# A hybrid encoder layer on eight cores: the order of the last keys, the last attention block, the scalings of W_out and the output projection

## The edit

It reorders the list and touches no operation. At the end of phase A, the last attention block's product with the values (po 15) and the last two transposes of attention (aT 14, 15) leave the last projection step; they now stand behind the first half of the last keys (kt 15 0) and between the last forward states (kvf 12 to 14). W_out's scalings 2 to 7 go behind kvf 14, and two more keys of phase B (E 14, bq 14) stand ahead of endA. In phase B, E goes ahead of hs (which is on ScalarE), and op ahead of kvb; op also leaves its place behind sq and rs.

```diff
-    pops = {13: (8, 6, 6, 8), 14: (4, 3, 7, 9), 15: (5, 7, 8, 9)}
+    pops = {13: (8, 6, 6, 8), 14: (4, 3, 7, 9), 15: (5, 7, 8, 6)}
...
-    assert not att
+    assert att == [("po", NT - 1), ("aT", NT - 2), ("aT", NT - 1)]
     back = order_b()
-    rest = [("kt", 15, 0), ("wo", 2), ("kvf", 12), ("wo", 3), ("kt", 15, 1), ("kvf", 13), ("wo", 4), ("kvf", 14), ("wo", 5), ("cf", 15)]
-    rest += [("wo", 6), ("wo", 7), ("endA",)]
-    while rest:
-        L += rest[:3] + back[:1]
-        rest, back = rest[3:], back[1:]
+    rest = [("kt", 15, 0), ("po", NT - 1), ("kvf", 12), ("kt", 15, 1), back[0], ("kvf", 13), ("aT", NT - 2), back[1], ("kvf", 14),
+            ("wo", 2), back[2], ("cf", 15), ("aT", NT - 1), ("wo", 3), ("wo", 4), back[3], back[4], ("wo", 5), back[5], ("wo", 6),
+            ("wo", 7), ("endA",)]
+    L, back = L + rest, back[6:]
     return L + back
...
     for n in range(NT - 1, -3, -1):
+        if n >= 0:
+            L.append(("E", n))
         if n + 2 < NT:
             L.append(("hs", n + 2))
         if n >= 0:
-            L += [("E", n), ("bq", n)]
+            L.append(("bq", n))
         if 0 <= n + 1 < NT:
             L += [("Rf", n + 1), ("Rb", n + 1)]
         if n >= 0:
             L.append(("S", n))
         if n + 2 < NT:
-            L.append(("hT", n + 2))
+            L += [("hT", n + 2), ("op", n + 2)]
         if n >= 0:
             L.append(("kvb", n))
         if n == -1:
             L.append(("fs", 1))
         if 0 <= n + 1 < NT:
             L += [("sq", n + 1), ("rs", n + 1)]
-        if n + 2 < NT:
-            L.append(("op", n + 2))
```

## What the kernel has to compute

```python
att = banded_attention(q_a, k_a, v_a, sink)            # blocks of 128, window 128, 8 heads of 64
att = rms_norm(att, g_attn_out)
h_fwd = mlstm_chunkwise(qm, km, vm, i_f, f_f)          # chunks of 128, 4 heads of 128
h_bwd = flip(mlstm_chunkwise(flip(qm), ..., flip(f_b)))
h_m = sigmoid(o_m) * rms_norm(h_fwd + h_bwd, g_mlstm_out)
mix = concatenate([att, h_m]) @ w_out
x = x + gate1 * mix
...                                                    # SwiGLU feed-forward, final norm
# inside mlstm_chunkwise, for each chunk:
kv_c = einsum('bchs,bchsk,bchsv->bchkv', w, kc, vc)    # keys times values
c_new = decay * c_st + inj * kv                        # the state that the scan carries
num = einsum(sc, vc) + inter * einsum(qc, c_prev)
```

## Baseline

| what | value |
|---|---|
| time, median of 3 runs | 1345.6 us (1344.4 to 1348.34) |
| time of the profiled execution | 1344.46 us |
| its span, slowest core | 1342.9 us (fastest core 1321.7 us) |
| busy, share of the span | TensorE 84%, VectorE 47%, ScalarE 43%, GpSimd 32% |
| 640 to 700 us: TensorE busy, granted clock, DMA share | 34.48 of 60 us, 0.64, 0.80 |
| 780 to 800 us: TensorE busy, granted clock, DMA share | 15.58 of 20 us, 0.93, 0.91 |
| 800 to 820 us: the same | 15.58 of 20 us, 0.93, 0.57 |
| output projection: first and last start | 707.2 and 858.4 us |

### Profiler output for the unedited kernel

How to read it: one execution, slowest core, us unless ns; L and a number is a source line. 1 busy time by engine, 2 the same in 40 slices (tenths; PEclk the granted TensorE clock), 3 DMA queues, 4 the chain that set the end, 5 groups by cost and what they waited for, 6 DMA issues and landing times.

```text
span 1342.9 us, 26783 instructions; the slowest of 8 cores (1321.7 to 1342.9 us)
## 1 busy us (share of the span) xinstructions
PE 1130.1 (84%) x9376; PEld 821.9 (61%) x9376; DVE 636.4 (47%) x1241; ACT 577.0 (43%) x1147; POOL 426.4 (32%) x434
## 2 busy tenths in 40 slices
PE   0369888899987798888657777799999999999996
PEld 0248777788654455454344555486776868678683
DVE  3447778887443444445466655532222323222231
ACT  2367666676554464655435555321221212112120
POOL 2516766776432210000124434121231312123102
PEclk9979999999998899899759989899999999999998
DMA  9965784542799655611786875321020201101000
GB/s 284 238 220 174 207 232 158 176 155 80 128 143 140 133 118 97 155 56 57 211 287 185 296 249 171 118 107 32 32 64 1 64 6 58 48 17 63 1 33 32
DMA packets 47266, 168.78 MB, mean 126 GB/s; under 512 B 5280, under 2 KB 13088, under 8 KB 44192
## 3 DMA queue, kind: packets, MB, share of 16 engines
q1 hardware_dynamic: 40656, 126.81, 28.8%
q0 software_dynamic: 4752, 24.53, 12.8%
q10 hardware_dynamic: 1728, 15.73, 3.6%
HBM read 162.06 MB, written 46.82 MB: 156 GB/s over the span
## 4 chain that ended last, share of the span: by engine, by line
PE 60%; DVE 10%; issue 9%; DMA 9%; ACT 8%; POOL 4%; SPq 1%; DVEq 0%; ACTq 0%; POOLq 0%
PE psum L931 23%; PE psum L953 11%; PE psum L628 6%; DMA x<-xp 3%; PE psum L881 3%; PE psum L716 2%; PE psum L608 2%; PE psum L703 2%; DVE cv L1379 2%; PE psum L611 2%; DMA qT_s<-qT_own 2%; DMA m_t<-m 2%; POOL xs L1788 2%; PE psum L749 1%; PE psum L747 1%
## 5 line engine op out<-in xcount | busy, mean ns | idle before, releaser
L931 PE MATMUL psum<-hfT,Wfi 128*128 128x256 bf16 x2816 | 312.8, 273 | 3.1 <-DVE hfT L1692 3.1
L931 PEld LDWEIGHTS psum<-hfT,Wfi 128*128 128x128 bf16 x2816 | 275.8, 98 | 37.6 <-issue 3.8
L1728 DVE TENSOR_TENSOR gu<-psum,sg 128x256 bf16<-128x256 f32 x176 | 73.2, 423 | 210.8 <-ACT sg L1291 210.0
L1291 ACT ACTIVATE sg<-psum 128x256 f32<-128x256 f32 x176 | 65.9, 383 | 232.2 <-PE psum L931 229.4
L1788 POOL TENSOR_SCALAR xs<-x,st 128x1024 f16<-128x1024 f32 x55 | 159.3, 2897 | 9.8 <-POOL st L1782 9.8
L953 PE MATMUL psum<-Wfo,gu 128*128 128x512 bf16 x704 | 153.3, 379 | 0.0
L628 PE MATMUL psum<-hT,Wk 128*128 128x258 bf16 x1024 | 130.8, 284 | 8.3 <-DVE cv L1382 5.9
L953 PEld LDWEIGHTS psum<-Wfo,gu 128*128 128x128 bf16 x704 | 68.9, 98 | 81.3
L628 PEld LDWEIGHTS psum<-hT,Wk 128*128 128x128 bf16 x1024 | 101.2, 101 | 25.0 <-issue 9.1
L594 PE MATMUL psum<-ident_h,xs 128*128 128x128 f16 x512 | 42.5, 232 | 67.9 <-POOL xs L1788 51.5
L1939 POOL TENSOR_TENSOR xb<-tt,xb 128x1024 f32<-128x1024 f32 x12 | 28.1, 2346 | 224.8 <-DVE tt L1751 224.8
(11 more groups left out here) (245 smaller groups left out, 1873.4 us busy)
## 6 DMA issues: line engine op xcount, KB each, us to landing
x<-xp SPq DMA_DIRECT2D x67, 512.0 KB, 5.0
wm<-w_mod SPq DMA_DIRECT2D x32, 512.0 KB, 4.3
wfi_s<-w_fi POOLq DMA_DIRECT2D x16, 704.0 KB, 17.7
Wfi<-wfi_s ACTq DMA_DIRECT2D x8, 1408.0 KB, 9.8
xb<-xp SPq DMA_DIRECT2D x16, 512.0 KB, 4.9
out<-oo SPq DMA_DIRECT2D x16, 512.0 KB, 3.0
x_s<-xb SPq DMA_DIRECT2D x13, 512.0 KB, 3.9
Wfo<-wfo_s SPq DMA_DIRECT2D x2, 2816.0 KB, 18.0
```

What stands on the lines that cost most here:

```text
L931: ins = pe.matmul(banks[m % 4][:, half * 256:(half + 1) * 256], lhsT=Wfi[kc][:, c0:c0 + 128], rhs=hfT_ring[gi % 2][:, kc, :], start=(kc == ...
L1291: act.activation(out=sg_ring[m % 3], in_=banks[m % 4][:, 0:256], func=AF.Silu).then_inc(s_sg, 1)
L1728: dve.tensor_tensor(out=gu[f], in0=banks[m % 4][:, 256:512], in1=sg_ring[m % 3], op=ALU.mult).then_inc(s_gu, 1)
```

## Expected

In phase B no engine is full; a two-limbed chain of waits sets the pace. The loop's 21 us, less about 6 for late loads, plus 2 at phase A's end, gave about 17 us off: 1329 us, range 1317 to 1342.

## On the chip

Run time went down by 1.0%.

The changed kernel takes 0.9899 of the time before, 95% interval 0.9874 to 0.9923, which is 13.6 us off 1346.16 us (the median of 8 runs of before, taken beside it): about 1332.6 us. A few of its runs in which the clock of one die was held down are left out of this ratio.

A forecast was written before the change was run, and what follows sets the result against it.

The forecast's parts named there:

- Two limbs set the pace, and the change cuts both: Phase B: waits run through the norm (Em behind hm) and the output projection (waiting 1.53 us for hf); both are cut.
- The new loop takes 8.8 us a block: Phase B: Em, hm, query decay, copy and hand-overs, three quarters of the projection, then to the next Em: 8.8 us.
- The old pace is 10.3 us a block, so the gain is 1.5 us a block: Phase B: two successive blocks averaged 10.3 us; against 8.8 that saves 1.5 us for some 14 blocks, 21 us.
- About 6 us are lost again because loads come late: Phase B: loads are dense and a faster loop meets them sooner, so about 6 us is taken off the gain.
- The end of phase A gives 2 us: End of phase A: keys start earlier, but W_out scalings 2 to 7 still wait for one another's buffers; 2 us gained.
- its slower case: Later scalings delay the barrier some 8 us and late block loads keep the loop's old pace: about 1353 us; slower, chance 0.07.

## Looking back

### Why the prediction was right, and which term was off

**The main cause** of the 1.0% is phase B's order: with it alone the kernel takes 0.9917 of the time and the loop of phase B 147.7 us instead of 157.3; with the end of phase A alone the ratio is 0.9991, with an interval that holds 1. And within phase B it is the two moves together: the block's pace was held by two chains of nearly equal length, one through the norm (9.54 us a block, measured with only the output projection moved ahead of keys times values) and one through the projection (9.51 us, with only the gate exponents moved ahead of the norm's scaling). With both moves the block is 8.97 to 9.0 us. A smaller part is that fewer blocks are long: 32 of 104 took more than 10.8 us before, 11 after.

- *Two limbs set the pace, and the change cuts both.* Right, as the two runs with one move each show. The moves are not two separate savings, though. With the new end of phase A, which these kernels share, the ordinary block (median) took 9.56 us with neither move, 9.51 with the gate exponents alone ahead of the norm's scaling, 9.54 with the projection alone ahead of keys times values, and 9.00 with both; the loop of phase B took 159.2, 157.2, 152.4 and 148.0 us (157.3 in the kernel before).
- *The new loop takes 8.8 us a block.* Measured 8.97, along the path that was forecast. The exponential of the gates, the norm's scaling and the query decay, one behind the other on ScalarE, took 3.28 us (3.2 forecast). The prediction then put the copy and hand-overs (1 us) and three quarters of the projection (2.7) into the loop. In the trace the projection starts 0.35 us after the query decay has been read, and all of its 3.61 us is on the chain: 3.96 in place of 3.7. What holds its start is the reader of the banks that it inherits, not the copy of its second half. From its end to the next exponential, with keys times values, it is 1.73 us (1.9 forecast).
- *The old pace is 10.3 us a block, so the gain is 1.5 us a block.* This gain is the mis-sized term. The old pace was the mean of two neighbouring blocks, 11.1 and 9.55 us, but the long kind is the minority: over all cores 32 of 104 blocks took more than 10.8 us, the median was 9.57 and the mean 10.12. The new pace with hardly a load late is 9.03 in the mean, where 8.8 was forecast. Either end is off by some 0.2 us, so the gain a block is 10.12 - 9.03 = 1.1 us and not 1.5; over the loop it is 157.3 - 143.7 = 13.6 us (with the weights' loads moved apart) and not 21.
- *Why some blocks took 11 us.* The projection ran in part at half clock there (up to 5.30 us instead of 3.61): 31 of the 32 blocks over 10.8 us hold a projection of more than 4.6 us. With the projection moved ahead, and nothing else in phase B, the blocks over 10.8 us fell to 3 of 104 (35 with phase A's new end alone): that, and not a shorter pace of the ordinary block (9.56 and 9.54), is what the projection's move brings by itself.
- *About 6 us are lost again because loads come late.* Right in kind and near in size: 148.0 - 143.7 = 4.3 us of the loop. TensorE's waits for the forward state grew from 1.9 us a core to 6.5. The faster loop waited, mostly in two places, up to 13 us for the 129 KB of a forward state, issued right behind a 2 MB group of keys and queries while 1.4 MB of feed-forward weights were under way. With two of the weights' loads moved to other blocks these waits fell to 1.1 us a core, and the kernel took 0.9865 of the time before.
- *The end of phase A gives 2 us.* Not shown. The first loads behind the barrier land sooner (5.4 us instead of 9.0 on one core), but the last scaling of W_out begins later behind phase A's last conv step (31.9 us instead of 29.3, mean of the cores), in the direction that the prediction had for its slower case. With the old end the stage took 42.7 us (before) and 43.3 (phase B's order alone), with the new end 41.3 (the change) and 43.6 (this part alone): no difference that stands out of the scatter.

The forecast of 1329 us was thus 3.6 us under the 1332.6 that the ratio gives, and that it came so near is partly luck: too large a gain in the loop, 21 instead of 13.6, and 2 us for the end of phase A were partly made up by taking off 6 for late loads where 4.3 were lost. In the two profiled executions the mean of the cores moved by 8.7 us only, but there the execution of before was a short one: its 1333.6 us lie below all of eighteen comparable executions of before on record (1336.2 to 1340.8), while six of the change have 1322.1 to 1329.6, 1325.3 in the mean. By all of these the cores' mean moved by 12 to 14 us, as the ratio has it (13.6, interval 10.4 to 17.0). The loop's 9.3 us, from one execution each, do not fill this quite; which stage holds the rest is not shown.

### What to carry to other kernels

When a loop's chain of waits changes from block to block, look for two limbs of nearly equal length; cutting one then brings little. Here the ordinary block went from 9.56 to 9.51 or 9.54 us with one limb cut, and to 9.00 with both. Where the chain of a profile shows a stretch without a name ("issue"), see in the timeline what the engine did then: here it was the exponential of the gates, still in the loop. Take the pace of a loop from all its blocks on all cores, not from two neighbours. And before a loop is made faster, list the bulk loads that start inside it: TensorE waited for late ones 1.9 us a core in the old loop and 6.5 in the new one, and moving two of the bulk loads to other blocks brought the loop from 148.0 to 143.7 us, with the feed-forward stretch no longer for it (483.1 us, 484.0 with the change). And where a difference is about 1%, compare the cores' mean over many executions, not one profile of each kernel.

### What the runs showed of the hardware

The granted clock of TensorE in one of the long blocks of before (core 1): the columns are the stretch, its length, the busy time of TensorE, of its weight loads, of VectorE, ScalarE and GpSimd, the granted clock, the DMA share and the GB/s.

```profile
...
776.00:778.00 2.00, 0.47 (x5) 0.24 (x3) 1.54 (x7) 1.11 (x2) 2.00 (x2) 0.97 0.72 106
778.00:780.00 2.00, 2.00 (x6) 0.63 (x5) 1.75 (x5) 1.28 (x8) 0.70 (x1) 0.50 0.98 265
780.00:783.00 3.00, 3.00 (x15) 1.33 (x14) 1.23 (x2) 1.28 (x4) 1.20 (x2) 0.78 0.93 305
...
```

The clock was at its full level (2.4 GHz) while TensorE waited 1.53 us for hf (VectorE's reading of the banks that the projection was to take), and at half (1.2 GHz) in the first part of the projection that followed. The wait alone does not tell which projection is hit: one block earlier it was 1.68 us, and the projection took 3.61 us. What decides it stays open here. Of 104 projections (the first and the last two of each core left out) 29 took over 4.6 us before and 4 after; with the weights' loads apart, none. A projection at full clock has 3.61 us for 16 matmuls, of which the last shows 0.38: 215 ns from start to start. In the half-clock part of the projection above (777.67 us) it is 427 ns. The Trainium skill, "TensorE: Matmul & The Clock Gate", section "Wait — 56ns, not 53.3ns?", gives 215.7 ns for 512 columns once warm and 426.7 cold, and the trace agrees at both.

A load on one engine's queue was late while bulk loads ran on another's: 11.44 us for 129 KB against a median of 5.2, and moving loads that only ScalarE's queue issues brought TensorE's waits for the forward state, which SyncE's queue loads, from 6.5 to 1.1 us a core. The Trainium skill, "DMA: Bandwidth & Descriptors", section "Issuing engines are not separate DMA queues", says that transfers started by different engines end up on the same 16 DMA engines and interleave; the run with the weights' loads apart agrees.
